# Expert weights of a routed feed-forward: 2 MB loads into two buffers in place of 1 MB loads into four

### Which function is being tuned?

```python
D_MODEL, SEQ, D_FF, N_EXPERTS, TOP_K = 1024, 256, 3072, 8, 2

def swiglu(h, wg, wu, wd):
    return (jax.nn.silu(h @ wg) * (h @ wu)) @ wd

def moe(h, router, wg, wu, wd):
    logits = (h @ router).astype(jnp.float32)
    vals, idx = lax.top_k(logits, TOP_K)
    w = jax.nn.softmax(vals, axis=-1)
    gates = jnp.sum(jax.nn.one_hot(idx, N_EXPERTS) * w[..., None], axis=-2)
    y = jnp.zeros_like(h)
    for e in range(N_EXPERTS):
        y = y + gates[..., e:e + 1] * swiglu(h, wg[e], wu[e], wd[e])
    return y
# second_block, layer 1:  x = x + g2 * moe(h, ...);  then a final rmsnorm
```

### Which lines change?

The two halves that lie beside each other become one load: four whole tiles of gate or up (4 KB per row), or four tiles of down in place of two. It is 2 MB, goes into one of two buffers, and the two buffers together are as large as the four were. A round has 18 loads, and the load of block b is issued when VectorE has finished with both halves of block b - 2. ScalarE and VectorE still work on pieces of 1 MB (`halved` picks the half; for gate and up a half is now four runs of 512 elements with gaps between them, for down it is contiguous). TensorE's program is not touched.

```diff
--- before.py
+++ after.py
@@ -2905,19 +2905,20 @@
     r = dict(shares=sb("shares", [P, 2, EXPERTS]), place_cols=sb("place_cols", [P, 2, EXPERTS]), first=sb("first", [P, ROUNDS + 1]),
              table=sb("round_table", [1, ROUNDS + 2], I32), ht=sb("h_tokens", [P, 2, D]))
     M = P
-    wide = [sb(f"wide{u}", [P, WIDE]) for u in range(U)]
-    wide_landed = [core.count(f"wide_landed_{u}") for u in range(U)]
+    UP2 = U // 2
+    wide = [sb(f"wide{u}", [P, 4, D]) for u in range(UP2)]
+    wide_landed = [core.count(f"wide_landed_{u}") for u in range(UP2)]
     gu, down = a["moe_gu"], a["moe_d"]
 
-    def load_gate_up(sp, u, w, t, half):
-        sp.dma_start(wide[u][:].rearrange("p (t n) -> p t n", t=4), gu[w, bass.ds(t, 4), :, 512 * half:512 * half + 512].rearrange("t p n -> p t n"))            .then_inc(wide_landed[u].sem, 16)
+    def load_gate_up(sp, u, w, t):
+        sp.dma_start(wide[u][:], gu[w, bass.ds(t, 4)].rearrange("t p n -> p t n")).then_inc(wide_landed[u].sem, 16)
 
     def load_down(sp, u, t):
-        sp.dma_start(wide[u][:].rearrange("p (t n) -> p t n", t=2), down[bass.ds(t, 2)].rearrange("t p n -> p t n")).then_inc(wide_landed[u].sem, 16)
+        sp.dma_start(wide[u][:], down[bass.ds(t, 4)].rearrange("t p n -> p t n")).then_inc(wide_landed[u].sem, 16)
 
     def first_loads(sp):
-        for u in range(U):
-            load_gate_up(sp, u, u // 2, 0, u % 2)
+        for u in range(UP2):
+            load_gate_up(sp, u, u % 2, 4 * (u // 2))
 
     route(core, a, r, first_loads)
     shares, place_cols, first, table, ht = (r[k] for k in ("shares", "place_cols", "first", "table", "ht"))
@@ -2946,6 +2947,12 @@
 
     SPREAD = (1, 3, 6, 7)
 
+    def halved(n, t):
+        whole = wide[n // 2 % UP2]
+        if n < T1:
+            return whole[:, :, 512 * (n % 2):512 * (n % 2) + 512], t[:]
+        return whole[:, 2 * (n % 2):2 * (n % 2) + 2, :], t[:].rearrange("p (t c) n -> p t (c n)", t=2)
+
     def n_rounds(eng):
         return eng.value_load(table[0:1, ROUNDS + 1:ROUNDS + 2], min_val=EXPERTS, max_val=ROUNDS)
 
@@ -2957,15 +2964,15 @@
         @block.sync
         def _(sp):
             def load(k, e, start):
-                for n in range(start, T):
-
-                    sp.wait_ge(lo_ready.sem, lo_ready.at(n - U + 1) + k * T)
-                    if n < T1:
-                        load_gate_up(sp, n % U, n % 4 // 2, e * FT + 4 * (n // 4), n % 2)
+                for b in range(start, T // 2):
+
+                    sp.wait_ge(lo_ready.sem, lo_ready.at(2 * (b - UP2) + 2) + k * T)
+                    if b < T1 // 2:
+                        load_gate_up(sp, b % UP2, b % 2, e * FT + 4 * (b // 2))
                     else:
-                        load_down(sp, n % U, e * FT + 2 * (n - T1))
-
-            load(0, 0, U)
+                        load_down(sp, b % UP2, e * FT + 4 * (b - T1 // 2))
+
+            load(0, 0, UP2)
             with sp.Fori(1, n_rounds(sp)) as k:
                 load(k, expert_of(sp, k), 0)
 
@@ -3095,9 +3102,11 @@
                         j = n // 4 - 1
                         act.wait_ge(used.sem, used.at(NB + 4 * j + 2) + k * T)
                         nc.scalar.activation(sg[:, j % 2, :], core.bank[G[j % 2]][:, :], ACT.Silu).then_inc(silued.sem, 1)
-                    act.wait_ge(wide_landed[n % U].sem, wide_landed[n % U].at(16 * (n // U + 1)) + k * (16 * T // U))
+                    u = n // 2 % UP2
+                    act.wait_ge(wide_landed[u].sem, wide_landed[u].at(16 * (n // U + 1)) + k * (16 * T // U))
                     act.wait_ge(used.sem, used.at(n + 1) + k * T)
-                    nc.scalar.activation(w_hi[n % NB][:].rearrange("p c n -> p (c n)"), wide[n % U][:], ACT.Copy).then_inc(hi_ready.sem, 1)
+                    source, high = halved(n, w_hi[n % NB])
+                    nc.scalar.activation(high, source, ACT.Copy).then_inc(hi_ready.sem, 1)
                     if n in (10, 14, 18, 22, 26, 28):
                         j = 5 if n == 28 else (n - 10) // 4
                         act.wait_ge(turned.sem, turned.at(j + 1) + k * J)
@@ -3154,8 +3163,8 @@
                 for n in range(T):
                     dve.wait_ge(used.sem, used.at(n + 1) + k * T)
                     dve.wait_ge(hi_ready.sem, hi_ready.at(n + 1) + k * T)
-                    nc.vector.tensor_tensor(w_lo[n % NB][:].rearrange("p c n -> p (c n)"), wide[n % U][:],
-                                            w_hi[n % NB][:].rearrange("p c n -> p (c n)").bitcast(F32), ALU.subtract).then_inc(lo_ready.sem, 1)
+                    source, high = halved(n, w_hi[n % NB])
+                    nc.vector.tensor_tensor(halved(n, w_lo[n % NB])[1], source, high.bitcast(F32), ALU.subtract).then_inc(lo_ready.sem, 1)
                     if n == 1:
                         for b in range(2):
                             low_outputs(k, b)
```

### What does the profiler show before the change?

How to read it: one execution, slowest core, us unless ns; L and a number is a source line. 1 busy time by engine, 2 the same in 40 slices (tenths; PEclk the granted TensorE clock), 3 DMA queues, 4 the chain that set the end, 5 groups by cost and what they waited for, 6 DMA issues and landing times. The chain is left out here.

```text
span 2777.3 us, 42352 instructions
## 1 busy us (share of the span) xinstructions
PE 2625.4 (95%) x14630; PEld 2265.1 (82%) x14630; DVE 1987.1 (72%) x2713; ACT 1387.2 (50%) x1699; POOL 0.2 (0%) x4
## 2 busy tenths in 40 slices
PE   8979878999999999999798998988999999999998
PEld 3769768888788889999687998876888888888886
DVE  6768235988777877776553653527898898898896
ACT  3444224133444444444343443326777777777775
POOL 0000000000000000000000000000000000000000
PEclk8989899999999999999899999998999999999999
DMA  6531223632678877877251554516999999999995
GB/s 243 212 114 46 69 76 123 185 119 77 226 262 295 299 277 246 291 245 248 75 189 55 183 181 141 175 51 237 357 365 339 354 362 340 356 361 339 371 343 201
DMA packets 223291, 626.83 MB, mean 226 GB/s; under 512 B 15297, under 2 KB 23521, under 8 KB 222817
## 3 DMA queue, kind: packets, MB, share of 16 engines
q1 hardware_dynamic: 223200, 625.64, 63.8%
HBM read 619.29 MB, written 6.29 MB: 225 GB/s over the span
## 5 line engine op out<-in xcount | busy, mean ns | idle before, releaser
L3157 DVE TENSOR_TENSOR wide_low<-wide,wide_high 128x2048 fp32r<-128x2048 f32 x288 | 656.8, 2289 | 97.9 <-ACT wide_high L3100 95.3
L3100 ACT ACTIVATE wide_high<-wide 128x2048 fp32r<-128x2048 f32 x288 | 552.4, 1918 | 179.4 <-PE bank L2990 141.9
L229 DVE TENSOR_TENSOR expert_tile_low<-slot,expert_tile_high 128x1024 fp32r<-128x1024 f32 x216 | 263.8, 1223 | 132.4 <-ACT expert_tile_high L221 128.2
L221 ACT ACTIVATE expert_tile_high<-slot 128x1024 fp32r<-128x1024 f32 x216 | 227.4, 1054 | 191.4 <-PE bank L238 83.6
L2986 PE MATMUL bank<-wide_high,xg_high 128*128 128x512 f32 x768 | 304.1, 396 | 4.3 <-ACT wide_high L3100 4.3
L2987 PE MATMUL bank<-wide_high,xg_low 128*128 128x512 f32 x768 | 300.3, 391 | 0.0
L2990 PE MATMUL bank<-wide_low,xg_high 128*128 128x512 f32 x768 | 206.1, 390 | 0.0
L237 PE MATMUL bank<-h_high,expert_tile_high 128*128 128x256 f32 x704 | 173.6, 284 | 0.0
L238 PE MATMUL bank<-h_low,expert_tile_high 128*128 128x256 f32 x704 | 173.0, 283 | 0.0
L1899 PE MATMUL bank<-expert_tile_high,act_hi 128*128 128x512 f32 x512 | 161.2, 396 | 12.2 <-DVE act_lo L2040 12.2
L2986 PEld LDWEIGHTS bank<-wide_high,xg_high 128*128 128x128 f32 x768 | 144.8, 189 | 33.4 <-ACT wide_high L3100 4.5
(11 more groups left out here) (508 smaller groups left out, 5125.6 us busy)
## 6 DMA issues: line engine op xcount, KB each, us to landing
wide<-in_moe_gu SPq DMA_DIRECT2D x192, 1024.0 KB, 5.4
wide<-in_moe_d SPq DMA_DIRECT2D x96, 1024.0 KB, 5.6
slot<-in_peer_u SPq DMA_DIRECT2D x128, 512.0 KB, 4.3
slot<-in_peer_v SPq DMA_DIRECT2D x128, 512.0 KB, 4.4
slot<-in_w_in SPq DMA_DIRECT2D x72, 512.0 KB, 3.5
picked_or_ada<-in_ada_w SPq DMA_DIRECT2D x48, 512.0 KB, 4.9
ada_slot<-in_ada_w SPq DMA_DIRECT2D x48, 512.0 KB, 4.5
slot<-in_ffn_gu SPq DMA_DIRECT2D x48, 512.0 KB, 3.3
```

The source lines that it names most:

```text
L221: core.nc.scalar.activation(self.tile_hi[:, place % 2], core.slot[u][:], ACT.Copy).then_inc(self.hi_ready.sem, 1)
L229: core.nc.vector.tensor_tensor(self.tile_lo[:, place % 2], slot[:], self.tile_hi[:, place % 2].bitcast(F32), ALU.subtract)\
L3100: nc.scalar.activation(w_hi[n % NB][:].rearrange("p c n -> p (c n)"), wide[n % U][:], ACT.Copy).then_inc(hi_ready.sem, 1)
L3157: nc.vector.tensor_tensor(w_lo[n % NB][:].rearrange("p c n -> p (c n)"), wide[n % U][:], w_hi[n % NB][:].rearrange("p c n -> p (c n)").bit ...
```

### How long did it take before?

| | us |
|---|---|
| time of 3 runs, median (lowest to highest) | 2777.84 (2774.09 to 2779.42) |
| span of the profiled execution, from first to last instruction | 2777.3 |
| of it the loop over the experts, from the first copy to the last subtraction | 1895 to 2750 |

### What happened to the run time?

Run time went up by 7.4%.

The change makes the kernel slower: 2981.52 us (2977.84 to 2989.38) against 2775.97 us, a ratio of 1.074 with a 95% interval of 1.072 to 1.076. The profiled execution has a span of 2987.6 us.

What follows compares the result with a forecast made beforehand. The prediction took each buffer's closed cycle as the bound: 7.5 us load plus 6.5 us copy and subtractions, some 14.3 us with extras, 3.58 us per half tile, adding 176 us to about 2950 us. It predicted 2945 us, range 2895 to 3010.

Steps and rivals of the forecast that it cites:

- the turn is closed: Routed experts' loop: each buffer cycles through load, first copy, two subtractions; two buffers out of phase don't shorten its 14.3 us.
- The way it could have been faster: Routed experts' loop: 4 KB rows land 2 MB in 5.2 us or less, TensorE keeps pace, 2741 us; no chance given.
- The landing of 2 MB: Load into one buffer: fixed 1.9 us plus 5.6 us, 7.5 us if the other buffer's load does not overlap.
- The line: Load time estimated from landings of 0.5 MB (3.3 us) and 1 MB (at best 4.7 us): 1.4 us per half megabyte.
- The gaps and VectorE's side work: Within a buffer's cycle: semaphores and VectorE's side work raise 14.0 us to some 14.3 us.
- the forecast sum of 2950 us: Routed experts' loop: 288 half tiles at 3.58 us instead of 2.97 us add 176 us, to about 2950 us.

### Why was the prediction right, and what was too small in it?

**What sets the time.** The changed kernel is slower by 205.5 us (2981.5 against 2776.0 us) because its two buffers of 2 MB can't be turned round fast enough. A buffer's turn is 7.7 us to land, 1.9 us for the first copy, 4.6 us for two subtractions and 0.7 us of gaps, 14.9 us in all; at TensorE's pace of 2.97 us a piece, two buffers, which hold four pieces of 1 MB, have 11.9 us. The loop therefore runs at 14.9 / 4 = 3.72 us a piece. With a third 2 MB buffer and nothing else changed the kernel took 2775.7 us, 0.9999 of before (0.9983 to 1.0015): that shows the cause. TensorE's granted clock, 0.98 in the changed loop against 1.00, does not bear on it, since ScalarE's copies wait for TensorE only 16.0 us in the whole loop.

**The mechanism held, step by step.** The prediction said that TensorE paced the loop before and that the loads would after. The waits of ScalarE's copies for TensorE fell from 141.9 to 16.0 us, those for loads rose from 36.5 to 405.5 us: 129 of the 144 loads were waited for, 3.1 us each. It said that the turn is closed and that running the two buffers out of phase does not shorten it. They did run out of phase, with loads that overlap by 0.7 us on average, and within a turn each step follows the one before almost at once: 0.1 us from landing to copy, 0.1 us from the second subtraction to the next issue.

**The way it could have been faster did not come.** The prediction named it: rows of 4 KB that bring 2 MB in 5.2 us (by its own sum 11.9 - 6.5 - 0.3 = 5.1 us) and win the 36.5 us for which ScalarE waited for loads before. They land in 7.4 us at best, 7.7 us as a median. The price was wrong as well: those waits were not on the path, since TensorE was shown busy for 853.0 of the loop's 855 us and waited for ScalarE once, 4.5 us. With three 2 MB buffers the copies waited 34.8 us for loads and TensorE paced the loop all the same. Nor are the 4 KB rows or the 2 MB loads slower in themselves: with each of the two buffers filled by two 1 MB loads (2 KB rows for gate and up, as before the change), both awaited before use, the kernel took 2990.7 us (one run), about as long as with 2 MB loads, and the DMA engines moved 280 GB/s at a share of 0.78 against 279 at 0.76. The Trainium skill, page "DMA: Bandwidth & Descriptors", section "Bandwidth", shows for loads issued by GpSimd that a larger load comes closer to the peak rate, and advises at least 1 MiB. For a single load issued by SyncE the traces agree: at best, 2 MB in 7.4 us is 283 GB/s and 1 MB in 4.7 us is 223 GB/s. The loop's rate fell all the same, from 348 to 279 GB/s: a load moves nothing for about 1.0 us after its issue and 0.4 us before its landing, and with two buffers hardly another load is under way to fill that time. All 16 DMA engines stood idle together for 191 us of the loop, against 31 us before.

**What was too small.** The turn was forecast at 14.3 us and measured at 14.9 us. The landing of 2 MB, drawn as a line through 3.3 us for 0.5 MB and 4.7 us for 1 MB, came to 7.5 us and was 7.7 us. The line joins a median and a minimum; through the two medians, 3.3 and 5.5 us, it would have given 9.9 us. The prediction's reason for the minimum, that the other buffer's load does not overlap, held nearly: the overlap was 0.7 us on average. The gaps and VectorE's side work were put at 0.3 us, without a row for it, and were 0.7 us; 0.3 us of that is VectorE's other work, which the program places between the two subtractions of a buffer. A buffer of before had only one subtraction. 0.6 us x 72 turns = 43 us; with it the forecast sum of 2950 us becomes 2993 us, beside a span of 2987.6 us in the profiled execution and a median of 2981.5 us. The predicted 2945 us, 5 us under the sum for no stated reason, was too low by 36.5 us; its range, 2895 to 3010 us, holds the measured time. The Trainium skill, page "DMA: Bandwidth & Descriptors", section "Anatomy of one DMA — SWDGE (gpsimd) path", gives a fixed 2.0 us and 436 GB/s for loads issued by GpSimd, hence an estimate of 6.8 us for 2 MB; the landing measured here, for loads issued by SyncE, is 7.7 us, and it decides.

**Which half of the change costs.** A joint buffer of two pieces does two things: nothing can be used before both have landed, and nothing can be refilled before both are used. Each was taken away alone, in two 2 MB buffers filled by 1 MB loads. With separate landings the kernel took 2823.7 us (turn 12.6 us), with separate releases 2839.2 us (turn 12.9 us), with both still joint 2990.7 us (turn 14.9 us, one run). Either brings back most of the loss, and neither alone comes under the 11.9 us; the kernel before, which has both apart, does (5.5 us to land, 1.9 us and 2.3 us, 9.7 us in all).

### What carries over to other kernels?

A load stream keeps up only if a buffer's turn (landing, every use up to the release, the next issue), divided by the pieces that all buffers hold, is below the consumer's time for a piece; work the sum out before pieces are merged, with the memory fixed. Merging two pieces into one load lengthens the turn twice, since the first is held back until the second lands and its room is held back until the second is used. Bigger loads can need more memory for the same overlap: here 48 KB per partition in 2 MB buffers did what 32 KB did in 1 MB buffers, and no better; nothing between was run.

### What did the runs show of the hardware?

Two loads of 1 MB that SyncE issued 0.55 us apart landed 5.1 and 7.8 us after the first issue: they were served largely one after the other and not side by side, or both would have landed at about the same time. That is why waiting for each half alone was worth about 167 us; had both landed at about 8 us, it would have been worth nothing.

A busy share hid the change of bottleneck: PE is shown busy for 88% of a loop in which ScalarE's copies wait 405.5 us for loads and only 16.0 us for TensorE, and PE's busy time for the same products grew from 853 to 937 us.
